# Two-block transformer kernel: first stage reordered, the SSD-to-merge barrier taken out, expert rows gathered in two halves

## The edit

In the first stage the rows of `x` are normalised and turned while w_ada loads, and stay in SBUF (`xT`) until the modulation is there; they are then modulated, split, and multiplied feature block by feature block (`x_made`), with the weights of the first queries halved between VectorE and GpSimd. `ctx` loads behind the first query weights, its squares are taken by VectorE, and TensorE turns it between the query blocks; only the keys wait for it (`ctx_made`). Each of the four w_ada results is turned into columns as soon as it is copied. The piece `ada4` comes after the keys instead of before them. The barrier ahead of the first queries and the one between SSD and merge are gone: the attention output is rounded inside the SSD stage, the gain row is made after the first merge product by GpSimd, and the sigmoid of the gates is taken in two halves. Rows are gathered for experts 0 to 7 before the first expert, and for experts 8 to 15 inside it. Some semaphores are shared (no work changes). The core of the diff, with blank lines left out:

```diff
-        ADA_AFTER = {"q0": (("ada4", 1),), "k0": (("ada5", 1),), "v0": (("ada6", 1), ("ada7", 1)),
+        ADA_AFTER = {"q0": (), "k0": (("ada4", 1), ("ada5", 1)), "v0": (("ada6", 1), ("ada7", 1)),
...
+        def first_norm(dve, i, src, xn):
+            link = stepper(dve, dve_step)
+            dve.wait_ge(std_done, i + 1)
+            link(dve.reciprocal(small[:, 16 + 2 * i:18 + 2 * i], small[:, 8 + 2 * i:10 + 2 * i]))
+            for t in range(TT):
+                dve.tensor_scalar(xn[:, t, :], src[:, t, :], small[:, 16 + 2 * i + t:17 + 2 * i + t], None, ALU.mult).then_inc(xn_done, 1)
...
+        def turn_rows(pe, xn, g, b):
+            for k in (2 * g, 2 * g + 1):
+                for t in range(TT):
+                    c = k % 2 * L + t * P
+                    last = pe.transpose(b[:, c:c + P], xn[:, t, k * P:(k + 1) * P], ident)
+            last.then_inc(tr_ready, 1)
...
+        def lower_rows(eng, i, k, made):
+            eng.wait_ge(whole_made, KT * i + k + 1)
+            eng.wait_ge(upper_made, KT * i + k + 1)
+            eng.tensor_tensor(hT_lo[:, k, i * L:(i + 1) * L], (x_whole, c_whole)[i][:, k, :], hT_hi[:, k, i * L:(i + 1) * L],
+                              ALU.subtract).then_inc(made, 1)
...
-            split_after(split_lower_pool, pool, "ada1")
-            for k in range(0, KT, 2):
-                lower_rows(pool, k)
+            lo, hi = halves_of("q0_0", ring_parts)
+            whole = halves_of("q0_0", ring)[0]
+            pool.wait_ge(hi_made, 1)
+            for c in range(1024, 2048, PIECE):
+                ins = pool.tensor_tensor(lo[:, c:c + PIECE], whole[:, c:c + PIECE], hi[:, c:c + PIECE], ALU.subtract)
+            ins.then_inc(first_lowered, 1)
+            pool.wait_ge(lo_made, 1)
+            split_lower_pool(pool, "q0_1")
+            for k in range(KT):
+                lower_rows(pool, 1, k, ctx_made)
+            pool.wait_ge(x_made, KT)
...
             pe.wait_ge(sT_ready, 1)
-            for i in range(ADA_FIRST):
-                ada_set(pe, i, bank[i]).then_inc(ada_ready, 1)
-            pe.wait_ge(ada_copied, ADA_FIRST)
-            ada_turn(pe, range(4 * ADA_FIRST), ada_rows, bank[4]).then_inc(ada_cols, 1)
-            first_turn_pe(pe, [xn1[:, i, :] for i in range(4)])
+            ada_set(pe, 0, bank[0]).then_inc(ada_ready, 1)
+            pe.wait_ge(first_in, 32)
+            pe.wait_ge(xn_done, TT)
+            for g in range(4):
+                if g == 3:
+                    pe.wait_ge(x_taken, 1)
+                turn_rows(pe, xn_x, g, bank[5 + g % 3])
+            for i in range(1, ADA_FIRST + 1):
+                if i < ADA_FIRST:
+                    ada_set(pe, i, bank[i]).then_inc(ada_ready, 1)
+                pe.wait_ge(ada_copied, i)
+                ada_turn(pe, range(4 * i - 4, 4 * i), ada_rows, bank[4]).then_inc(ada_cols, 1)
...
+            ada_copy(0)
+            for g in range(4):
+                dve.wait_ge(tr_ready, g + 1)
+                dve.tensor_copy(xT[:, 2 * g:2 * g + 2, :], bank[5 + g % 3][:, :].rearrange("p (k l) -> p k l", k=2)).then_inc(x_taken, 1)
+            for i in range(1, ADA_FIRST):
+                ada_copy(i)
+            dve.wait_ge(pcol_in, 16)
+            dve.wait_ge(ada_cols, ADA_FIRST)
+            dve.scalar_tensor_tensor(mul1[:, 0, :], mod[:, 8:16], 1.0, pc("pre_mix", 0, 8), ALU.add, ALU.mult).then_inc(mul1_ready, 1)
+            lo, hi = halves_of("q0_0", ring_parts)
+            dve.wait_ge(hi_made, 1)
+            dve.tensor_tensor(lo[:, 0:1024], halves_of("q0_0", ring)[0][:, 0:1024], hi[:, 0:1024], ALU.subtract).then_inc(lo_made, 1)
+            dve.wait_ge(mul1_ready, 1)
+            dve.wait_ge(x_taken, 4)
+            for k in range(KT + 1):
+                if k < KT:
+                    whole_rows(dve, 0, k)
+                if k:
+                    lower_rows(dve, 0, k - 1, x_made)
+            dve.wait_ge(ctx_in, 16)
+            for t in range(TT):
+                dve.tensor_tensor_reduce(out=xn_c[:, t, :], in0=ctx[:, t, :], in1=ctx[:, t, :], scale=1.0, scalar=0.0,
+                                         op0=ALU.mult, op1=ALU.add, accum_out=small[:, 2 + t:3 + t]).then_inc(sq_done, 1)
+            first_norm(dve, 1, ctx, xn_c)
...
+            def turn_ctx(first):
+                def turn(pe):
+                    pe.wait_ge(xn_done, 2 * TT)
+                    for g in (first, first + 1):
+                        if g >= 2:
+                            pe.wait_ge(ctx_taken, g - 1)
+                        turn_rows(pe, xn_c, g, bank[6 + g % 2])
+                return turn
...
+            if hf == 0:
+                pe.wait_ge(first_lowered, 1)
+                roped_groups(pe, "q0", hT, L, "swap16", lambda: ada_sets("q"), lambda pe, k: pe.wait_ge(x_made, k + 1),
+                             {0: tables, 1: turn_ctx(0), 2: turn_ctx(2)})
+                roped_groups(pe, "k0", hT, 2 * L, "swap16", lambda: ada_sets("k"), lambda pe, k: pe.wait_ge(ctx_made, k + 1))
...
+                if hf == 0 and b in (1, 2):
+                    for g in (2 * b - 2, 2 * b - 1):
+                        take_ctx(act, g)
+                    for g in (2 * b - 2, 2 * b - 1):
+                        upper_ctx(act, g)
...
+            pool.wait_ge(y_ready, GB * SSD_G)
+            grow_pool_in(pool, 0, gdiag4)
+            pool.dma_start(masks[:, :, :], d["masks"]).then_inc(tab_in, 16)
+            pool.wait_ge(gemm_ready, GROUP["gates"] + GATES)
+            pool.dma_start(tab, d["tab"][:, 4:8, :]).then_inc(tab_in, 16)
...
+            take_gate(12)
+            act.wait_ge(y_ready, GB * SSD_G)
+            act.copy(oT_hi[:, :, :], oT).then_inc(o_gates_y_rounded, 1)
+            for i in range(13, GATES):
...
+            dve.wait_ge(o_gates_y_rounded, 1)
+            dve.tensor_tensor(oT_lo[:, :, :], oT, oT_hi[:, :, :], ALU.subtract).then_inc(o_y_made, 1)
...
         def merge_pe(pe):
-            grow_pe(pe, 0, gdiag4)
             pe.wait_ge(o_y_made, 1)
             feat_groups(pe, "na", 0, (oT_hi, oT_lo), 0, L, GROUP["na"], 8)
+            grow_pe(pe, 0, gdiag4)
...
-            act.copy(oT_hi[:, :, :], oT).then_inc(o_gates_y_rounded, 1)
-            act.activation(gT[:, :, :], gT[:, :, :], ACT.Sigmoid).then_inc(o_gates_y_rounded, 1)
             act.dma_start(xres, d["x"].rearrange("(t p) n -> p t n", p=P)).then_inc(x_in, 16)
+            act.wait_ge(gemm_freed, GROUP["gates"] + GATES)
+            act.activation(gT[:, 0:8, :], gT[:, 0:8, :], ACT.Sigmoid).then_inc(o_gates_y_rounded, 1)
             for i in range(2):
                 h = slice(8 * i, 8 * i + 8)
+                act.wait_ge(y_norm, 8 * i + 8)
                 act.copy(yT_hi[:, h, :], yT[:, h, :]).then_inc(o_gates_y_rounded, 1)
+            act.activation(gT[:, 8:16, :], gT[:, 8:16, :], ACT.Sigmoid).then_inc(o_gates_y_rounded, 1)
...
+            gather(pe, 0)
+        HALF = NE // 2
+        def gather(pe, half):
+            banks = (0, 1, 2, 3) if half == 0 else (2, 3)
+            experts = slice(HALF * half, HALF * half + HALF)
             for k in range(KT):
-                if k >= 4:
-                    pe.wait_ge(gather_read, k - 3)
+                n, b = KT * half + k, bank[banks[k % len(banks)]][:, 0:HALF * CAP]
+                if k >= len(banks):
+                    pe.wait_ge(gather_read, n - len(banks) + 1)
                 for t in range(TT):
                     if k == 0:
-                        pe.wait_ge(place_pick_ready, t + 2)
+                        pe.wait_ge(place_pick_ready, 2 * half + t + 2)
                         pe.wait_ge(xn_split, 1)
-                    pe.matmul(bank[k % 4][:, :], xn_hi[:, t, k * P:(k + 1) * P], pick5[:, t], start=t == 0, stop=False)
-                    last = pe.matmul(bank[k % 4][:, :], xn_lo[:, t, k * P:(k + 1) * P], pick5[:, t], start=False, stop=t == TT - 1)
+                    pe.matmul(b, xn_hi[:, t, k * P:(k + 1) * P], pick5[:, t, experts], start=t == 0, stop=False)
+                    last = pe.matmul(b, xn_lo[:, t, k * P:(k + 1) * P], pick5[:, t, experts], start=False, stop=t == TT - 1)
                 last.then_inc(gather_ready, 1)
+        def gathered(dve, half):
+            banks = (0, 1, 2, 3) if half == 0 else (2, 3)
+            for k in range(KT):
+                dve.wait_ge(gather_ready, KT * half + k + 1)
+                dve.tensor_scalar(xgT[:, k, HALF * CAP * half:HALF * CAP * (half + 1)], bank[banks[k % len(banks)]][:, 0:HALF * CAP],
+                                  mul2[:, k:k + 1], mod[:, 24 + k:25 + k], ALU.mult, ALU.add).then_inc(gather_read, 1)
...
+            for half in range(2):
+                experts = slice(HALF * half, HALF * half + HALF)
+                for t in range(TT):
+                    dve.tensor_tensor(pick5[:, t, experts], code[:, t, experts].unsqueeze(2).broadcast_to([P, HALF, CAP]),
+                                      numbers.unsqueeze(1).broadcast_to([P, HALF, CAP]), ALU.is_equal).then_inc(place_pick_ready, 1)
```

(61 more changed lines are left out.)

231 lines of the change are left out of this document (107 added, 124 removed).

## The computation

```python
def _modulate(x, g, shift, scale):
    return _rmsnorm(x, g) * (1 + scale) + shift
def _ada(cvec, w_ada, b_ada):
    mod = jax.nn.silu(cvec) @ w_ada + b_ada
    return jnp.split(mod, N_MOD, axis=-1)
def _merge(o_na, y_ssd, gates, w_br_na, w_br_ssd, w_out):
    g_na, g_ssd = jnp.split(gates, 2, axis=-1)
    u = jax.nn.sigmoid(g_na) * (o_na @ w_br_na) + jax.nn.sigmoid(g_ssd) * (y_ssd @ w_br_ssd)
    return u @ w_out
def _token_mixer(h, hc, w_in, ...):
    q, k, v, z, xbc, dt_raw, gates = _split_in(h @ w_in)
    qc, kc, vc, zc, xbcc, dtc, gates_c = _split_in(hc @ w_in)
    o_na = _neighbourhood_attention(rope(q), rope(k), v, kc, vc, na_rpb)
    y = ...  # scan over the tokens, started from the states that the context leaves
    return _merge(o_na, _ssd_gated_norm(y, z, ssd_norm), gates, w_br_na, w_br_ssd, w_out)
def _ec_moe(h, w_router, w_eg, w_eu, w_ed):
    aff = jax.nn.softmax((h @ w_router).astype(jnp.float32), axis=-1)
    gate, idx = lax.top_k(jnp.transpose(aff, (0, 2, 1)), cap)       # cap = 32 tokens
    xg = h[b_idx, idx]
    hid = silu(einsum('becd,edf->becf', xg, w_eg)) * einsum('becd,edf->becf', xg, w_eu)
    yo = einsum('becf,efd->becd', hid, w_ed) * gate[..., None]
    return zeros_like(h).at[b_idx, idx].add(yo)
```

## Baseline

| | before |
|---|---|
| measured time, median of 3 (range) | 2437.32 us (2429.34 to 2438.06) |
| profiled execution: its own time / span | 2443.16 us / 2441.4 us |
| TensorE busy (PE) | 1959.5 us, 80% |
| VectorE, ScalarE, GpSimd busy | 841.8, 701.6, 242.0 us |
| granted clock of TensorE, mean | 0.898 |
| chain that ended last | PE 50%, DMA 35%, DVE 8%, ACT 4% |

### One profiled run, no edit

How to read it: one execution, slowest core, us unless ns; L and a number is a source line. 1 busy time by engine, 2 the same in 40 slices (tenths; PEclk the granted TensorE clock), 3 DMA queues, 4 the chain that set the end, 5 groups by cost and what they waited for, 6 DMA issues and landing times.

```text
span 2441.4 us, 27354 instructions
## 1 busy us (share of the span) xinstructions
PE 1959.5 (80%) x11132; PEld 1235.7 (51%) x11132; DVE 841.8 (34%) x1494; ACT 701.6 (29%) x1234; POOL 242.0 (10%) x223
## 2 busy tenths in 40 slices
PE   5989999999887656566666565656989999889999
PEld 3757677778873111111111111114847986667985
DVE  3351577885552000000000000004555643455643
ACT  3251446667441000000000000003344533354531
POOL 2100044445001000000000000001000000020000
PEclk7998899999999887888887888887959999999999
DMA  7543033434577999999999999995504554314553
GB/s 285 195 172 134 22 114 103 121 124 153 180 279 294 427 428 429 428 428 428 428 428 429 429 428 428 429 428 229 208 11 147 182 198 192 108 66 141 179 193 117
DMA packets 65860, 619.03 MB, mean 254 GB/s; under 512 B 8017, under 2 KB 16593, under 8 KB 21217
## 3 DMA queue, kind: packets, MB, share of 16 engines
q1 hardware_dynamic: 53888, 597.93, 60.8%
q10 hardware_dynamic: 9520, 11.54, 1.8%
q0 software_dynamic: 2352, 8.19, 1.0%
HBM read 616.52 MB, written 1.11 MB: 253 GB/s over the span
## 4 chain that ended last, share of the span: by engine, by line
PE 50%; DMA 35%; DVE 8%; ACT 4%; issue 2%; ACTq 0%; SPq 0%; DVEq 0%
DMA ring<-in_w_edown 17%; DMA ring<-in_w_eup 16%; PE bank L496 10%; PE bank L498 10%; PE bank L497 10%; PE bank L584 2%; PE bank L2429 2%; DVE work L1724 2%; PE bank L2177 2%; PE bank L2198 2%; PE bank L555 2%; DMA ring<-in_w_ada 1%; PE bank L1135 1%; PE bank L569 1%; PE bank L841 1%
## 5 line engine op out<-in xcount | busy, mean ns | idle before, releaser
L478 POOL TENSOR_TENSOR ring_parts<-ring,ring_parts 128x512 fp32r<-128x512 f32 x136 | 183.3, 1379 | 1296.4 <-ACT ring_parts L461 1294.5
L461 ACT CAST ring_parts<-ring 128x2048 fp32r<-128x2048 f32 (+2 forms) x137 | 253.0, 1848 | 156.2 <-DMA ring<-in_w_mlp_out 89.4
L2244 DVE TENSOR_TENSOR work<-bank,work 128x512 f32<-128x512 f32 x14 | 9.7, 692 | 802.7 <-PE bank L2177 802.7
L2177 PE MATMUL bank<-ring,work 128*32 128x512 f32 x1024 | 169.5, 796 | 139.0 <-DMA ring<-in_w_egate 78.1
L467 DVE TENSOR_TENSOR ring_parts<-ring,ring_parts 128x2048 fp32r<-128x2048 f32 (+1 forms) x99 | 224.6, 2274 | 140.0 <-ACT ring_parts L461 135.5
L2198 PE MATMUL bank<-ring,work 128*32 128x512 f32 x1024 | 172.2, 805 | 115.0 <-DMA ring<-in_w_edown 108.9
L496 PE MATMUL bank<-hT_hi,ring_parts 128*128 128x256 f32 (+1 forms) x576 | 198.8, 345 | 11.7 <-POOL ring_parts L478 7.8
L2177 PE MATMUL bank<-work 128*32 128x512 f32 x1024 | 145.6, 699 | 76.4 <-DMA work<-in_w_eup 65.5
L498 PE MATMUL bank<-hT_hi,ring_parts 128*128 128x256 f32 (+1 forms) x576 | 189.5, 329 | 0.0
L497 PE MATMUL bank<-hT_lo,ring_parts 128*128 128x256 f32 (+1 forms) x576 | 189.3, 329 | 0.0
L496 PE MATMUL bank<-hn_hi,ring_parts 128*128 128x256 f32 x640 | 184.1, 288 | 3.8 <-DVE hn_lo L717 3.8
(11 more groups left out here) (367 smaller groups left out, 3216.7 us busy)
## 6 DMA issues: line engine op xcount, KB each, us to landing
ring<-in_w_edown SPq DMA_DIRECT2D x64, 2048.0 KB, 26.3
work<-in_w_egate SPq DMA_DIRECT2D x32, 2048.0 KB, 26.0
ring<-in_w_egate SPq DMA_DIRECT2D x32, 2048.0 KB, 26.1
ring<-in_w_eup SPq DMA_DIRECT2D x32, 2048.0 KB, 26.4
work<-in_w_eup SPq DMA_DIRECT2D x32, 2048.0 KB, 26.0
ring<-in_w_mlp_in SPq DMA_DIRECT2D x32, 1024.0 KB, 4.9
ring<-in_w_mlp_out SPq DMA_DIRECT2D x32, 1024.0 KB, 4.8
ring<-in_w_ada SPq DMA_DIRECT2D x12, 2048.0 KB, 10.7
```

What stands on the lines that cost most here:

```text
L461: act.copy(halves_of(name, ring_parts)[1], halves_of(name, ring)[0]).then_inc(hi_made, 1)
L478: ins = pool.tensor_tensor(lo[:, c:c + PIECE], whole[:, c:c + PIECE], hi[:, c:c + PIECE], ALU.subtract)
L2177: last = pe.matmul(bank[which][32 * n:32 * n + 32, :], xg[:, e2, 2 * c + k2, :], w[:, k2, 512 * n:512 * n + 512], start=c == 0 and k2 == 0 ...
```

## A guess before measuring

The prediction took three places to hold back all that follows, with the experts bound by their loads at 428 GB/s. Its terms, 13 + 7 + 4 = 24 us, took 2437 to 2413 us, range 2402 to 2425 us.

## Timing with the edit

Change in run time: -1.1%.

The changed kernel takes 2407.34 us (median of 4 runs, 2406.46 to 2408.35); the kernel before took 2436.70 us beside it (4 runs, 2429.34 to 2438.06). The ratio is 0.9886 with a 95% interval of 0.9865 to 0.9906, a gain of 29.4 us, or 23 to 33 us by the interval. In the runs made for the experiments the same two kernels stand at 2409.81 us (6 runs) and 2431.74 us (11 runs), ratio 0.9916 (0.9902 to 0.9930), a gain of 21.9 us, or 17 to 24 us. The profiled execution took 2408.35 us, against 2443.16 us before.

What follows compares the result with a forecast made beforehand.

Steps and rivals of the forecast that it cites:

- the first stage: Last w_ada product to first queries and keys: first query at 35 to 37 us, 19 us earlier; 13 us counted as kept.
- the gather: Ahead of the first expert: half-width picks and results shorten VectorE's 7.31 us of reads; first release 4 us earlier.
- the carrying through the experts: Experts, about 752 to 1690 us, bound by loads: earlier gains reach the end only if the first slot release moves too.
- SSD to merge: Merge follows the gates at about 613 instead of 622.38 us; gain row still costs some 2 us; 7 us counted.
- The way to no gain: Keys' chain through VectorE, ScalarE, GpSimd stalls first stage; VectorE's y splits hold merge: 2438 us; chance 0.10 for within 0.5%.

## Looking back

### Why the prediction was right

The time forecast was 2413 us, 24 us less than before, from 13 us in the first stage, 7 us between SSD and merge and 4 us in the gather. Measured were 29.4 us in the first measurement (4 runs of each kernel) and 21.9 us when both were run again (11 and 6 runs). The direction, the places and the carrying through the experts held; the sizes of two terms did not, one too high and one too low, so that the sum came near is partly luck.

**The main cause.** Two stretches of about equal worth no longer hold TensorE up: the one between the last w_ada product and the first keys, and the one between the last gate and the first merge matmul. In the runs made for the experiments, where the changed kernel gained 21.9 us, the new first stage alone gained 10.2 us, and putting the old one back cost 11.0 us; putting the old SSD-to-merge passage back cost 11.2 us; putting the single gather back cost 1.5 us.

**It all reaches the end.** The prediction held that the experts are bound by their loads, so that a shift of the first release goes through. It did: the release (the moment at which the first expert's matmuls free a place for new weights) moved by 28.7 us (751.74 to 723.02 us), and the first load of values behind all 16 experts too (1697.19 to 1668.49 us). In ten traces this stretch took 943.83 to 946.17 us, whatever stood in front of it. Of the 28.7 us, 2.4 us arose in attention and SSD, whose work is the same in both kernels. The second half of the gather, now inside the first expert, delays the loads of the next one by 6 us for a moment (their shift falls from 28.7 to 22.7 us) and is made up within that expert.

**The first stage, forecast at 13 us.** The first query was put at 35 to 37 us and started at 35.01 us. The rest of the step was that some 6 us go to the context between the query blocks: the keys start at 57.43 us, where they started at 73.15 us before, and by the first load of the second v weights (174.64 and 162.26 us) 12.4 us are left in this pair of traces. By times it is 10 to 11 us, so the term was sized some 2 to 3 us too high. A likely reason is in the row it started from: 6.99 us for 16 column blocks, at a granted clock of 0.50, and the first query at 55.31 us. The same code, in another run, took 4.98 us for the blocks at 0.73 and started the queries at 51.91 us; against the changed kernel run again, that trace gives the stage 8.3 us. The prediction also put 4 column blocks behind the last w_ada product; there are 8, in 2.30 us, not far from its 1.8 us. What the parts do: with ctx ahead of the queries the kernel took 2412.92 us and the queries started at 51.2 us; with the old order of loads it took 2412.86 us, 3.1 us more than the changed kernel run beside it and within the spread, and the queries, whose own weights then landed 7 us later, started at 42.05 us. With all 16 blocks behind the last product the first query came 4.8 us later, but the time rose by only 0.6 us, inside its spread: the blocks' price at the end is open. What the barrier, the turning of x ahead of the modulation and the place of the fifth w_ada piece are each worth was not run alone.

**SSD to merge, forecast at 7 us.** This is the step that was mis-sized most: it brings 9.7 us by the first pair of traces (8.4 to 9.8 us over three traces with the old passage) and 11.2 us by the times. The forecast counted the gap (TensorE from 613 to 622.38 us) and took off about 2 us for the gain row. The loads of w_ssd indeed move 10.8 us against those of w_na, and 2.7 us are given back by the gain row, 1.88 us at the full clock, and a wait of 0.7 us for VectorE. Missed was the clock. The last gate matmul and the first merge matmul start 9.5 us apart in before (612.86 and 622.38 us) and 0.1 us apart in the changed kernel; the loads move 1.4 us more than that, by the clock behind it: in before it is 0.68 in the first microseconds of the merge (622 to 626 us), in the changed kernel 1.00, as TensorE comes to it straight from the gates. And 1.6 us more come at the output product, where an idle time of 1.81 us on TensorE stands in both: behind it the clock is 0.76 in before and 1.00 in the changed kernel. This part is not a sure price of the old merge, as one of its three traces keeps 1.00 there. The Trainium skill, page "TensorE: Matmul & The Clock Gate", section "What's actually happening", says that the throttled state is the default and that activity releases it; the trace agrees at the start of the merge, with 0.68 behind the 6.48 us of idle time and 1.00 without it.

**The gather, forecast at 4 us.** In the trace it is 4.1 us: VectorE's eight reads fall from 7.31 to 3.70 us, and from the loads ahead of the routing to the first release it takes 28.1 us with the halves and 32.3 us without. The times give 1.5 us for it, with spreads of 6 to 9 us on both sides, too wide to judge by. The traces settle more: at the next layer's first v load, behind the experts, the three kernels that gather once lie 3.8 us (in the mean, with ranges that don't touch) behind the seven that gather in halves, counted from a load ahead of the gather. So the 4 us go through the experts; at the end of the kernel they are not shown.

**The way to no gain** was that the keys' chain through three engines and the splits of y would hold both places up. The chain does cost something (a wait of 2.06 us for the norm of ctx), and the splits 0.7 us; neither comes near the gains.

### What to carry to other kernels

Here the stage bound by loads gave nothing back and took nothing from a shift in front of it: what started it 28.7 us sooner ended it 28.7 us sooner, so time saved ahead of such a stage can be counted at its full size. In a passage between two dense stretches of matmuls, count the idle time, the work done in it, and the low clock behind it; the last was left out here, and it was the larger part of what the forecast missed in that passage. Do not size a gain by one trace of the old kernel: look for what in that row depends on the clock, and take the difference of medians over many runs; 4 runs of each kernel gave 29.4 us and a larger set 21.9 us.

### What the runs showed of the hardware

**Stretches of the same code with attention in them differ by 4 to 7 us from run to run.** Ten traces (before, the changed kernel twice, seven variants of them) hold three stretches whose work the variants do not change, but for half of the gather, which in seven of them lies inside the first expert. Lengths in us, from one load issue to another:

| stretch | shortest | longest |
|---|---|---|
| first load of the second v weights to the first z weights | 126.74 | 131.36 |
| first w_mlp_in load to first w_mlp_out load, first of the two layers | 158.60 | 165.56 |
| first release of an expert place to the next layer's v weights | 943.83 | 946.17 |

The first two hold attention, where TensorE has idle times, and the third only loads. In the first two the granted clock goes with the length in all ten traces, while TensorE's instructions are the same 621 and 886: in the first it is 0.89 where 126.7 us pass and 0.86 where it is 131.0 us or more, in the second 0.91 at 158.6 us and 0.85 at 165.4 us or more. Part of the first shows it: in the repetition of the changed kernel, whose first stretch took 131.01 us,

```profile
245.00:270.00 25.00, 21.55 (x142) 16.00 (x143) 13.41 (x30) 10.97 (x24) 0.00 (x0) 0.88 0.00 1
```

and in the variant with one gather, whose stretch took 126.77 us:

```profile
245.00:266.00 21.00, 17.55 (x134) 12.75 (x133) 12.21 (x25) 9.73 (x21) 0.00 (x0) 0.97 0.00 1
```

The longer stretch goes with the lower clock, 0.88 against 0.97, and the 4.2 us between the two are the size of the whole gather term.

**VectorE beside GpSimd.** A product of 128x8 elements on VectorE took 0.17 us when GpSimd was idle and 1.01 and 1.18 us while GpSimd split weights, in the same code. Other products of this form and size beside GpSimd took 0.28 to 1.06 us, as the one for ctx in the changed kernel:

```profile
38.25 8.23 POOL L479 TENSOR_TENSOR ring_parts<-ring,ring_parts 128x512 fp32r<-128x512 f32 x4 [4.20 <-ACT ring_parts L462]
39.08 0.16 DVE L918 TENSOR_TENSOR modc<-bank,pcol 128x16 f32<-128x16 f32 x1
39.27 1.04 DVE L919 SCALAR_TENSOR_TENSOR mul<-modc,pcol 128x8 f32<-128x8 f32 x1
```

The sum just ahead of it, which reads one of its inputs from PSUM (`bank`), took 0.16 us in the same place. The Trainium skill, page "SBUF — State Buffer", section "Who interferes with whom", says that a VectorE instruction with two inputs in SBUF contends with a GpSimd instruction that reads SBUF, and that one with a single input there, outside the 2-port modes, does not; the rows agree with both, but no run here took GpSimd's work away to prove it.
